# Second output projection by token tile, with the residual transposes and the router matmuls inside it, in a two-layer decoder trunk

### What is the reference?

```python
res = res + mixed @ w_out[l]

h = _rmsnorm(res, norm_ffn_g[l])
# l = 1: top-2 of 8 experts
logits = (h @ w_router).astype(f32)
top_v, top_i = lax.top_k(logits, TOP_K)
gw = jax.nn.softmax(top_v, axis=-1)
gate = jnp.sum(jax.nn.one_hot(top_i, N_EXPERTS, dtype=f32) * gw[..., None], axis=-2)
for e in range(N_EXPERTS):
    y = y + gate[..., e:e + 1] * _swiglu(h, w1[e], w3[e], w2[e]).astype(f32)
res = res + y
...
def _rmsnorm(x, g):
    y = xf * lax.rsqrt(jnp.mean(xf * xf, axis=-1, keepdims=True) + EPS)
    return (y * g.astype(jnp.float32)).astype(x.dtype)
```

### What does the change do?

The second projection now goes token tile by token tile, both feature halves inside a tile. The raw residual rows are transposed (not the normalised ones) and multiplied by the router, whose rows have been scaled by the norm's gain; three of the four groups of transposes and the first tile's router matmuls stand inside the projection's loops. A token's rstd is positive and common to its eight logits, so it leaves the choice of experts as it is, and it enters only the difference of the two best logits, ahead of the softmax. Each tile's norm is made on its own, and the gates are finished later, with an event of their own for GpSimd. The second layer's two projection chunks lie in ring slots 1 and 2 (3 and 4 before), and a chunk is given free in the second tile.

```diff
--- before.py
+++ after.py
@@ -244,7 +244,7 @@
         chunks, FIRST_PART = [], 8
 
 
-        SLOTS = [0, 1, 2, 3, 4, 0, 1, 2] + [0, 1, 2, 3, 4, 0, 3, 4]
+        SLOTS = [0, 1, 2, 3, 4, 0, 1, 2] * DEPTH
 
         def slot_of(i):
             return SLOTS[i]
@@ -646,21 +646,46 @@
 
             def output_projection_tokens(l):
 
-                for half in range(2):
-                    w = chunk_ready(pe, f"out{l}{half}")
-                    for t in range(RT):
-                        tok = slice(N_META + P * t, N_META + P * t + P)
+                for t in range(RT):
+                    tok = slice(N_META + P * t, N_META + P * t + P)
+                    for half in range(2):
+                        w = chunk_ready(pe, f"out{l}{half}")
                         name = f"rt{t}{half}"
                         b = open_group(pe, name)
                         for k in range(KD):
                             if half == 0 and t == 0:
                                 mix_ready(l, k)
                             mm(b[:, :], mixedT[:, k, tok], w[:, k, :], k == 0, False)
+                            if k == 4 and (t or half):
+                                turn_tokens(t if half else 0, 1 - half)
+                            if k == 6 and t and half:
+                                logits(0)
                         for j in range(4):
                             ins = mm(b[:, P * j:P * j + P], resT[:, 4 * half + j, tok], ident, False, j == 3)
                         close_group(ins, name)
-                    pe.wait_ge(bank_full[groups[name][0]], groups[name][1] + 1)
-                    pe.sem_inc(chunk_used, 1)
+                        if t:
+                            pe.wait_ge(bank_full[groups[name][0]], groups[name][1] + 1)
+                            pe.sem_inc(chunk_used, 1)
+                turn_tokens(1, 1)
+                logits(1)
+
+            def turn_tokens(t, half):
+                evacuated(pe, f"rt{t}{half}")
+                name = f"mh{t}{half}"
+                b = open_group(pe, name)
+                for j in range(4):
+                    ins = nc.tensor.transpose(b[:, P * j:P * j + P],
+                                              racc[:, t, 512 * half + P * j:512 * half + P * j + P], ident)
+                close_group(ins, name)
+
+            def logits(t):
+                pe.wait_ge(ev("router_scaled"), 1)
+                b = open_group(pe, f"lg{t}")
+                for k in range(KD):
+                    if k % 4 == 0:
+                        evacuated(pe, f"mh{t}{k // 4}")
+                    ins = mm(b[:, 0:NE], mhT[:, k, P * t:P * t + P], router[:, k, :], k == 0, k == KD - 1)
+                close_group(ins, f"lg{t}")
 
 
             def dense_up(c):
@@ -735,23 +760,6 @@
             output_projection_tokens(1)
 
 
-            for j in range(4):
-                b = open_group(pe, f"mh{j}")
-                for k in range(2):
-                    for t in range(RT):
-                        if j == 0 and k == 0:
-                            pe.wait_ge(ev("htok"), t + 1)
-                        ins = nc.tensor.transpose(b[:, (2 * k + t) * P:(2 * k + t + 1) * P],
-                                                  htok[:, t, (2 * j + k) * P:(2 * j + k + 1) * P], ident)
-                close_group(ins, f"mh{j}")
-            pe.wait_ge(ev("router_loaded"), 16)
-            for t in range(RT):
-                b = open_group(pe, f"lg{t}")
-                for k in range(KD):
-                    if t == 0 and k % 2 == 0:
-                        evacuated(pe, f"mh{k // 2}")
-                    ins = mm(b[:, 0:NE], mhT[:, k, P * t:P * t + P], router[:, k, :], k == 0, k == KD - 1)
-                close_group(ins, f"lg{t}")
             chosen = sm(48, 16)
             pe.wait_ge(ev("chosen"), 1)
             for name, mats in (("rank0", [(tri, 0)]), ("rank1", [(onesF, 0), (tri, 1)]),
@@ -775,6 +783,7 @@
                 ins.then_inc(ev("gathered"), 1)
 
             def gather_first():
+                pe.wait_ge(ev("htok"), RT)
                 pe.wait_ge(ev("sel_ready"), 1)
                 for d in range(KD):
                     b = bank[2 + d // 4]
@@ -1064,6 +1073,7 @@
             step(g.tensor_scalar(y_at, y_at, float(P * (BLOCKS - 1)), None, ALU.add))
             step(g.tensor_copy(ints[:, 14:18], y_at))
             step(g.tensor_scalar(last_at, rows, first_last, None, ALU.subtract))
+            pool.wait_ge(ev("gates"), 1)
             for t in range(RT):
                 step(g.tensor_scalar(selg[:, t, :], slot_iota, last_at[:, t:t + 1], gates[0][:, t:t + 1],
                                      ALU.is_equal, ALU.mult))
@@ -1138,10 +1148,10 @@
                     act.wait_ge(ev("diff_out"), before_layer(l, "diff_out") + h)
                 rstd_first(b[:, 0:L], "head_rstd_first")
 
-            def token_rstd(squares, event):
-                act.wait_ge(ev(squares), RT)
-                chain(nc.scalar.activation(sm(114, 2), sm(100, 2), ACT.Ln, bias=eps_col, scale=1.0 / D))
-                nc.scalar.activation(sm(114, 2), sm(114, 2), ACT.Exp, scale=-0.5).then_inc(ev(event), 1)
+            def token_rstd(t, n, squares, event):
+                act.wait_ge(ev(squares), t + n)
+                chain(nc.scalar.activation(sm(114 + t, n), sm(100 + t, n), ACT.Ln, bias=eps_col, scale=1.0 / D))
+                nc.scalar.activation(sm(114 + t, n), sm(114 + t, n), ACT.Exp, scale=-0.5).then_inc(ev(event), 1)
 
             def params_turned():
                 b = take(act, "prm")
@@ -1357,27 +1367,38 @@
             act.dma_start(g_ffn_b, a["norm_ffn_g"][1, :].partition_broadcast(P)).then_inc(ev("row_gains"), 16)
             act.dma_start(g_fin_b, a["final_norm_g"].partition_broadcast(P)).then_inc(ev("row_gains"), 16)
 
-            for half in range(2):
-                for t in range(RT):
-                    b = take(act, f"rt{t}{half}")
-                    release(copy(racc[:, t, 512 * half:512 * half + 512], b[:, :]), f"rt{t}{half}")
-            evacuated(act, "rt01")
-            evacuated(act, "rt11")
-            for t in range(RT):
+            def tokens_out(t, half):
+                b = take(act, f"rt{t}{half}")
+                release(copy(racc[:, t, 512 * half:512 * half + 512], b[:, :]), f"rt{t}{half}")
+
+            def tokens_turned(t, half):
+                b = take(act, f"mh{t}{half}")
+                release(copy(mhT[:, 4 * half:4 * half + 4, P * t:P * t + P], b[:, :].rearrange("p (k t) -> p k t", k=4)),
+                        f"mh{t}{half}")
+
+            def token_norm(t):
+                evacuated(act, f"rt{t}1")
                 nc.scalar.activation(htok[:, t, :], racc[:, t, :], ACT.Square, accum_out=sm(100 + t, 1)
                                      ).then_inc(ev("token_squares"), 1)
-            token_rstd("token_squares", "token_rstd_first")
+                token_rstd(t, 1, "token_squares", "token_rstd_first")
+
             def split_hi(j, m):
 
                 act.wait_ge(mslot_full[m % MRING], 16 * ((NC // MRING) * j + m // MRING + 1))
                 copy(w_hi[:, m % SPLITS, :], mslot(m)).then_inc(ev("split_hi"), 1)
 
-            act.wait_ge(chunk_used, len(chunks))
+            tokens_out(0, 0)
             split_hi(0, 0)
+            tokens_turned(0, 0)
+            tokens_out(0, 1)
+            token_norm(0)
+            tokens_turned(0, 1)
+            tokens_out(1, 0)
             split_hi(0, 1)
-            for j in range(4):
-                b = take(act, f"mh{j}")
-                release(copy(mhT[:, 2 * j:2 * j + 2, :], b[:, :].rearrange("p (k t) -> p k t", k=2)), f"mh{j}")
+            tokens_turned(1, 0)
+            tokens_out(1, 1)
+            tokens_turned(1, 1)
+            token_norm(1)
             split_hi(0, 2)
             act.wait_ge(ev("margin"), 1)
             nc.scalar.activation(sm(104, 2), sm(106, 2), ACT.Exp).then_inc(ev("margin_exp"), 1)
@@ -1422,7 +1443,7 @@
                 act.wait_ge(ev("final_ready"), t + 1)
                 nc.scalar.activation(htok[:, t, :], racc[:, t, :], ACT.Square, accum_out=sm(100 + t, 1)
                                      ).then_inc(ev("final_squares"), 1)
-            token_rstd("final_squares", "final_rstd_first")
+            token_rstd(0, RT, "final_squares", "final_rstd_first")
 
 
         @block.vector
@@ -1779,26 +1800,33 @@
                     dve.wait_ge(ev("h2"), KD)
 
 
-            def token_rstd(step, event):
-
-                dve.wait_ge(ev(event), 1)
-                step(v.tensor_scalar(sm(116, 2), sm(100, 2), 1.0 / D, EPS, ALU.mult, ALU.add))
-                step(v.tensor_tensor(sm(116, 2), sm(116, 2), sm(114, 2), ALU.mult))
-                step(v.tensor_tensor(sm(116, 2), sm(116, 2), sm(114, 2), ALU.mult))
-                step(v.tensor_scalar(sm(116, 2), sm(116, 2), -0.5, 1.5, ALU.mult, ALU.add))
-                step(v.tensor_tensor(sm(102, 2), sm(116, 2), sm(114, 2), ALU.mult))
-
-            token_rstd(step, "token_rstd_first")
```

(48 more changed lines are left out.)

### What did one profiled run look like?

How to read it: one execution, slowest core, us unless ns; L and a number is a source line. 1 busy time by engine, 2 the same in 40 slices (tenths; PEclk the granted TensorE clock), 3 DMA queues, 4 the chain that set the end, 5 groups by cost and what they waited for, 6 DMA issues and landing times.

```text
span 1635.7 us, 21034 instructions
## 1 busy us (share of the span) xinstructions
PE 1559.7 (95%) x7530; PEld 1254.6 (77%) x7530; DVE 1234.5 (75%) x1291; ACT 925.3 (57%) x896; POOL 218.1 (13%) x241
## 2 busy tenths in 40 slices
PE   7999989999899996999999999999999999999896
PEld 5646779999764655888888887887887887887684
DVE  5878348544466714888888988888888888888987
ACT  1315243344201513777777777777777777777675
POOL 4354000300044301500000000000000000002800
PEclk9999899999999976999999999999999999999999
DMA  8301247853701512999999999999999999999991
GB/s 280 135 0 52 72 140 253 289 180 104 252 6 52 205 52 90 357 372 365 390 373 366 387 374 363 388 380 356 394 375 366 394 375 358 394 375 359 382 365 47
DMA packets 210570, 442.56 MB, mean 271 GB/s; under 512 B 13571, under 2 KB 40777, under 8 KB 210521
## 3 DMA queue, kind: packets, MB, share of 16 engines
q1 hardware_dynamic: 203832, 427.42, 71.9%
q0 software_dynamic: 3168, 11.54, 1.8%
q10 hardware_dynamic: 3520, 2.95, 0.7%
HBM read 426.15 MB, written 15.73 MB: 270 GB/s over the span
## 4 chain that ended last, share of the span: by engine, by line
PE 88%; DVE 6%; ACT 3%; issue 2%; POOL 1%; DMA 0%; DVEq 0%; ACTq 0%; POOLq 0%
PE bank L400 86%; DVE weights_lo L1798 2%; PE bank L807 1%; ACT weights_hi L1124 1%; DVE expert_gT_lo L1863 0%; PE bank L563 0%; ACT late_region L1124 0%; PE bank L722 0%; DVE rstd L1448 0%; DMA late_region<-in_x 0%; DVE rstd L1444 0%; DVE rstd L1445 0%; PE bank L744 0%; DVE small L1627 0%; DVE attn_temps L1623 0%
## 5 line engine op out<-in xcount | busy, mean ns | idle before, releaser
L1798 DVE TENSOR_TENSOR weights_lo<-weight_ring,weights_hi 128x2048 fp32r<-128x2048 f32 x339 | 785.0, 2319 | 121.4 <-ACT weights_hi L1124 121.2
L1124 ACT ACTIVATE weights_hi<-weight_ring 128x2048 fp32r<-128x2048 f32 x339 | 650.2, 1918 | 193.5 <-PE bank L400 193.4
L400 PE MATMUL bank<-weights_hi,expert_hT_hi 128*128 128x512 f32 x896 | 355.4, 397 | 4.3 <-DVE weights_lo L1798 2.1
L400 PE MATMUL bank<-weights_hi,expert_hT_lo 128*128 128x512 f32 x896 | 350.1, 391 | 0.0
L400 PE MATMUL bank<-weights_lo,expert_hT_hi 128*128 128x512 f32 x896 | 349.6, 390 | 0.0
L400 PEld LDWEIGHTS bank<-weights_hi,expert_hT_hi 128*128 128x128 f32 x896 | 168.6, 188 | 41.6 <-DVE weights_lo L1798 6.1
L400 PEld LDWEIGHTS bank<-weights_hi,expert_hT_lo 128*128 128x128 f32 x896 | 168.6, 188 | 36.1
L400 PEld LDWEIGHTS bank<-weights_lo,expert_hT_hi 128*128 128x128 f32 x896 | 168.8, 188 | 33.6
L400 PE MATMUL bank<-weights_hi,expert_gT_hi 128*128 128x512 f32 x448 | 175.6, 392 | 10.1 <-DVE expert_gT_lo L1863 9.4
L400 PE MATMUL bank<-weights_hi,expert_gT_lo 128*128 128x512 f32 x448 | 174.5, 389 | 0.0
L400 PE MATMUL bank<-weights_lo,expert_gT_hi 128*128 128x512 f32 x448 | 174.3, 389 | 0.0
(11 more groups left out here) (323 smaller groups left out, 1750.0 us busy)
## 6 DMA issues: line engine op xcount, KB each, us to landing
weight_ring<-in_moe_w SPq DMA_DIRECT2D x336, 1024.0 KB, 7.4
weight_ring<-in_dense_w SPq DMA_DIRECT2D x32, 1024.0 KB, 6.3
weight_ring<-in_w_in SPq DMA_DIRECT2D x8, 2048.0 KB, 12.7
weight_ring<-in_w_out SPq DMA_DIRECT2D x4, 2048.0 KB, 7.8
h_slots<-attn_temps SPq DMA_DIRECT2D x12, 512.0 KB, 8.0
attn_temps<-h_slots POOLq DMA_DIRECT2D x7, 512.0 KB, 6.8
y_slots<-hT POOLq DMA_DIRECT2D x7, 512.0 KB, 5.9
y_slots<-attn_temps SPq DMA_DIRECT2D x5, 512.0 KB, 8.0
```

Of the source, the lines that this page charges most:

```text
L400: return nc.tensor.matmul(o, lhsT, rhs, start=start, stop=stop)
L1124: return nc.scalar.activation(dst, src, ACT.Copy)
L1798: v.tensor_tensor(w_lo[:, m % SPLITS, :], mslot(m), w_hi[:, m % SPLITS, :].bitcast(F32), ALU.subtract).then_inc(ev("split_lo"), 1)
```

### What were the times without the change?

| | |
|---|---|
| median of 3 runs | 1632.68 us (1632.35 to 1634.5) |
| profiled execution: time, span | 1637.26 us, 1635.7 us |
| mean granted clock of TensorE | 0.971 |
| busy share: TensorE (PE), VectorE (DVE), ScalarE (ACT), GpSimd (POOL) | 95%, 75%, 57%, 13% |
| chain that ended last | PE 88%, DVE 6%, ACT 3%, issue 2%, POOL 1% |
| DMA | 442.56 MB, mean 271 GB/s over the span |

### What did the forecast say?

TensorE's serial chain before the TensorE-filled expert loop was taken as the bound: 17.1 us less remaining tail and work moved into the projection saves 6.1 to 10.3; taking 9 gave 1623.7 us, range 1620.0 to 1629.0.

### Did it help?

Faster: a run takes 0.60% less time than it did.

| | before | after |
|---|---|---|
| median of 5 runs each, same chip | 1632.68 us (1630.95 to 1634.56) | 1623.99 us (1621.85 to 1625.38) |
| ratio, 95% interval | | 0.9940 (0.9929 to 0.9952) |
| profiled execution: time, span | 1637.26, 1635.7 us | 1623.99, 1622.5 us |
| mean granted clock | 0.971 | 0.977 |

The change made the kernel faster by 8.7 us in the medians; by the ratio it is 9.8, with an interval of 7.8 to 11.6 us. The two profiled spans differ by more, 13.2 us.

What follows compares the result with a forecast made beforehand.

Steps and rivals of the forecast that it cites:

- The place and the sign: Ahead of the expert loop, where TensorE is busy 793 of 800 us: time taken off reaches the end; faster with 0.88.
- What is left of the tail: Between last projection group and router matmuls' end: copies, four transposes, half a tile's router records and hand-overs, 3.3 us.
- The slow case of this term: The same remaining work at the old tail's slow rates, 0.23 us a transpose and 0.21 a router record: 4.9 us.
- What moves into the projection: Twelve transposes and 16 router records inside the already full projection: 3.5 us at the fast rate, 6.1 at the slow.
- The tail before: Old kernel, from the last projection group's end (618.54 us) to the router matmuls' end (635.66): 17.1 us.
- the best case: Whole saving at the fast rates: 17.1 - 3.3 - 3.5 = 10.3 us; the worst was 6.1.
- An even trade behind the logits: On VectorE behind the logits: the second tile's norm replaces the count and gates, so nothing shrinks there.
- The strongest way to a slower kernel: Expert loop limited by the weight stream: five later chunks cost 14 us against 9 gained, 1637.7 us; slower had 0.04.

### Why was the prediction right, and which of its terms were mis-sized?

The change made the kernel faster by 8.7 us (1632.68 to 1623.99; ratio 0.9940, interval 0.9929 to 0.9952). The main cause is the serial tail between the last projection matmul and the last router matmul, and within it the norm: before, TensorE waited 5.9 us there for copied, squared, normalised rows, and only then transposed them and multiplied them by the router. The raw rows need one copy, and the wait is 0.69 us. With the normalised rows put back into the changed kernel, its tile order and the first tile's work inside the projection kept, the time rose to 0.9990 of the kernel before (0.9982 to 0.9999): 8.2 us of the gain were gone. With the raw rows kept and all transposes and router matmuls behind the projection, 6.9 us of it stayed (0.9958).

- **The place and the sign: right.** The prediction said that what is taken off ahead of the expert loop reaches the end, because TensorE is busy for 793 of 800 us in it. The row is the same after, 793.13 of 800, and the loop's length did not change beyond its first microseconds (970.94 and 969.35 us in the two profiles, 969.44 in the kernel with the new slots alone).
- **What is left of the tail: right.** Forecast 3.3 us at the full clock; measured 3.09, at a granted clock of 1.00. It is made up a little differently: the second copy runs beside the first half of the router records, and all 16 of them (1.91) stand in the chain. The slow case of this term, given as 4.9, adds up to 4.3 from its own rates (0.6 + 0.9 + 0.6 + 1.7 + 0.5).
- **What moves into the projection: a little too dear.** Forecast 3.5 us at the fast rate; the trace shows three times 0.44 for the transposes and 1.70 for the router matmuls, 3.0. (Beside the first profile the projection grew by only 1.9, because its first 16 records took 9.36 us there and 8.18 in the changed kernel.) With all of it put behind the projection again, the projection took 33.2 us instead of 36.0.
- **The tail before, the term that was mis-sized.** The prediction took 17.1 us from one profile. In an execution of the same instructions with other ring slots for the two projection chunks (a kernel which timed 1.0002 of the one before) the tail took 14.0. The difference is the 32 router records, 6.83 us at a granted clock of 0.50 and 3.74 at 0.95. The first execution was long for this kernel, 1637.26 us against a median of 1632.68. With it, tail and projection give 17.1 - 3.1 - 3.0 = 11.0, over the 10.3 that the prediction called the best case; with the second, 14.0 - 3.1 - 3.0 = 7.9, near the 8.7 measured. The forecast of 9 came out because it was put towards the middle, not because its base was sound: that part is luck.
- **The clock behind the tail: left out.** The prediction priced the clock only in the tail. In the profiles it also set the loop's start (18 matmul records in the first 4 us at 1.00, 11 at 0.57; 1.6 us) and the closing scatter, where the changed kernel's profile gave 1.6 us back: its eight matmul records there ran at a mean clock of 0.70, the kernel before had 1.00. The change does not decide the loop's start: of six profiled kernels it was 1.00 in two, the changed one and the one before with new ring slots, and 0.57 in four, among them one that has the short tail at full clock.
- **An even trade behind the logits: right within the scatter.** 14.64 us before (13.93 in the kernel before with new ring slots), 14.45 after.
- **The strongest way to a slower kernel, a loop limited by the weight stream: did not happen.** With the new ring slots alone the kernel timed 1.0002 of the one before (0.9991 to 1.0012), and in the first 950 us of the loop the queue waited 735 us for free slots, 737 before. A DMA busy share of 1.01 meant transfers under way at all times here, not a queue that others wait for. The price of this path was also too high. The prediction had two expert chunks in ahead of the projection's end instead of six, and five late ones for 14 us; in the traces it is four instead of seven, so three are late, 8.4 us by the same rate, and the prediction's own sum for this path would have been 1632.1 us instead of 1637.7, no slower than the kernel before.

How much the interleaving itself brings is less sure than the norm's part. With transposes and router matmuls behind the projection the kernel timed 0.9958 (0.9945 to 0.9971), 2.9 us above the change as it is, with intervals that overlap. In its trace the tail grew from 3.1 to 5.7 us and the projection shrank by 2.8, so in plain work the two places are even. The loop's start at a clock of 0.57 cost 1.7 us more and the closing scatter at full clock gave 1.6 back, and the 3.6 us by which its profiled span is longer lie almost wholly ahead of the projection (3.3), in instructions that both kernels share. So the interleaving is not shown to bring anything.

Measured from the projection's first matmul to the end of the span, what lies ahead drops out: the profiles took 1051.2 us (kernel before), 1047.8 (before, new ring slots), 1047.5 (before, six matmuls more in the wait), 1045.2 (changed, normalised rows put back), 1039.3 (changed, all behind the projection) and 1039.0 (changed). Only the two with raw rows transposed are near 1039. The clock at the two ends of the loop moves these figures too, by 1.6 us at its start and up to 3.0 at the closing scatter (3.70 to 6.73 us), but by less than the 6.2 us between the changed kernel and the one with the normalised rows put back.

What kept the clock up or let it fall is seen in one direction: with six matmuls more in the kernel before, in TensorE's 5.9 us of waiting, the mean granted clock of the tail was 0.93 instead of 0.63 and 0.74 in two executions without them, and the 15 transposes behind the wait took 1.86 us instead of 3.46 and 3.40. The kernel as a whole gained 1.6 us at most likely, with an interval from 0.9979 to 1.0000. The Trainium skill ("TensorE: Matmul & The Clock Gate", "What's actually happening") states that TensorE runs throttled at 1.2 GHz unless recent activity has released it to 2.4, and that the point of change differs from run to run of the same kernel. The traces here agree: the same 32 router records took 3.74 us in one execution and 6.83 in another, of two kernels that differ in ring slots alone.

### What carries over to other kernels?

Where a norm stands between a projection and a choice (top-k, argmax), look for what the choice does not need: a positive factor common to a token's logits can enter later, and the gain vector can go into the small weights once, which takes the squares, rstd and scaled rows (5.9 us of waiting here for two tiles, 4.7 for one) out of the chain. Price a stretch with long waits of TensorE from two or more executions before a forecast, and compare the profiled execution's time with the median: small matmuls behind a wait ran at 0.12 or 0.21 us a record by the clock they met, and that alone moved the tail by 3 us.

### What did the runs show of the hardware?

- A wait of about 5 us cost more than itself. With the normalised rows put back, TensorE waited 4.71 us, and the work right behind it lost about 2.6 us to the clock: eight transposes took 1.97 us instead of about 1.0, and 16 router records 3.56 instead of 1.91. How long the slow clock lasts is not fixed: behind a wait of 5.93 us the transposes were slow in both executions (3.46 and 3.40 us for 15), but the 32 router records after them took 6.83 us in one and 3.74 in the other.
- At a granted clock of 1.00, 16 float32 transposes of 128x128 with their weight loads took 1.94 us, 0.12 each; in the kernel before, 15 took 3.46 at 0.50. That is from start to start; one by itself is recorded at 0.27 us at 1.00 and 0.42 at 0.50. The Trainium skill ("TensorE: Matmul & The Clock Gate", "Part 4: PE-mode transpose") gives about 275 ns for one of bf16 in a kernel; the 0.27 us of a float32 one here agree with it, and in a row they overlap, so that eight or 16 of them cost less than half of that each.
- Executions of one kernel scatter by more than most of the differences that were sought between the experiments. 29 runs of the kernel before lay between 1630.81 and 1637.98 us; four of them between 1637.54 and 1637.98, and the other 25 below 1635.2.
